# Mixture-of-experts loop: the down product placed one expert later, and expert weights moved in halves

## What was changed

The down product of expert e is issued behind the gate and up products of expert e + 1, and its sum into the tokens behind those of e + 2; ScalarE and VectorE follow the same order. Each slot's weights come in two transfers of 1 MB, each with its own wait on the product that read that half (new semaphores for half products), and TensorE waits for each half on its own. SyncE asks first for both first halves of gate and up, then for both second halves, and for the down weights of the expert before behind them. At the end of a layer the last down product and the sums of the last two experts stand behind the loop.

The diff without the lines that only declare semaphores:

```diff
@@ -590,19 +593,20 @@
 
         def experts_sp(sp, l):
 
-            def load_one(e, par, n, k):
+            def load_half(e, par, n, k, second):
 
                 srcs = [a["moe_w_gate"][l, bass.ds(e, 1)].rearrange("o (p c) n -> (o p) c n", c=NC),
                         a["moe_w_up"][l, bass.ds(e, 1)].rearrange("o (p c) n -> (o p) c n", c=NC),
                         a["moe_w_down"][l, bass.ds(e, 1)].rearrange("o (p c) n -> (o p) c n", c=4)]
-                s = expert_slot(par, k)
+                s, c = expert_slot(par, k), (NC if k < 2 else 4)
+                part = slice(c // 2, c) if second else slice(0, c // 2)
                 if not (isinstance(n, int) and n == 0):
-                    sp.wait_ge(s_up if k < 2 else s_down, EXPERTS * l + e - 1)
-                sp.dma_start(slot_w(s, NC if k < 2 else 4), srcs[k]).then_inc(s_full[s], 16)
-
-            def load_expert(e, par, n):
-                for k in range(3):
-                    load_one(e, par, n, k)
+                    sp.wait_ge((s_up if k < 2 else s_down) if second else (s_uph if k < 2 else s_dnh), EXPERTS * l + e - 1)
+                sp.dma_start(slot_w(s, c)[:, part, :], srcs[k][:, part, :]).then_inc(s_rest[2 * (k // 2) + par] if second else s_full[s], 16)
+
+            def load_one(e, par, n, k):
+                for second in (False, True):
+                    load_half(e, par, n, k, second)
 
             if l == 0:
                 sp.wait_ge(s_yav, 4)
@@ -623,11 +627,20 @@
                 load_one(1, 1, 0, 0)
                 load_one(1, 1, 0, 1)
                 load_one(1, 1, 0, 2)
-            for e in (2, 3):
-                load_expert(e, e % 2, 1)
+            def load_in(e, par, n):
+                for second in (False, True):
+                    for k in range(2):
+                        load_half(e, par, n, k, second)
+
+            load_in(2, 0, 1)
+            load_in(3, 1, 1)
+            load_one(2, 0, 1, 2)
             with sp.Fori(2, EXPERTS // 2) as i:
-                load_expert(2 * i, 0, i)
-                load_expert(2 * i + 1, 1, i)
+                load_in(2 * i, 0, i)
+                load_one(2 * i - 1, 1, i - 1, 2)
+                load_in(2 * i + 1, 1, i)
+                load_one(2 * i, 0, i, 2)
+            load_one(EXPERTS - 1, 1, EXPERTS // 2 - 1, 2)
 
 
         @block.sync
@@ -993,10 +1006,10 @@
                     ins = pe.transpose(XTB[:, TB * c:TB * c + TB], cut[:, c, :], ident[0:TB, 0:TB])
                 return ins
 
-            def mm_in(o_, par, gate_w, up_w):
-
-
-                for c in range(NC):
+            def mm_in(o_, par, gate_w, up_w, lo=0, hi=NC):
+
+
+                for c in range(lo, hi):
                     pe.matmul(o_[0:TB, :], xT[par][:, c, :], gate_w[:, c, :], start=(c == 0), stop=(c == NC - 1))
                     ins = pe.matmul(o_[TB:2 * TB, :], xT[par][:, c, :], up_w[:, c, :], start=(c == 0), stop=(c == NC - 1))
                 return ins
@@ -1008,8 +1021,8 @@
                     ins = pe.transpose(HTB[:, TB * c:TB * c + TB], cut[:, c, :], ident[TB:2 * TB, TB:2 * TB])
                 return ins
 
-            def mm_down(par, w):
-                for c in range(4):
+            def mm_down(par, w, lo=0, hi=4):
+                for c in range(lo, hi):
                     for half in range(2):
                         ins = pe.matmul(YB[TB * half:TB * half + TB, :], hT[par][:, c, :], w[:, c, 512 * half:512 * half + 512], start=(c == 0), stop=(c == 3))
                 return ins
@@ -1040,7 +1053,9 @@
                     pe.wait_ge(s_xr, B + e + 1)
                     if not (isinstance(e, int) and e == 0):
                         pe.wait_ge(s_h, B + e)
-                    mm_in(GU, par, slot_w(expert_slot(par, 0)), slot_w(expert_slot(par, 1))).then_inc(s_up, 1)
+                    mm_in(GU, par, slot_w(expert_slot(par, 0)), slot_w(expert_slot(par, 1)), 0, NC // 2).then_inc(s_uph, 1)
+                    pe.wait_ge(s_rest[par], 32 * (16 * l + n + 1))
+                    mm_in(GU, par, slot_w(expert_slot(par, 0)), slot_w(expert_slot(par, 1)), NC // 2, NC).then_inc(s_up, 1)
 
                 def hidden_turned(e, par):
 
@@ -1056,7 +1071,9 @@
                     pe.wait_ge(s_hr, B + e + 1)
                     if not (isinstance(e, int) and e == 0):
                         pe.wait_ge(s_y0, B + e)
-                    mm_down(par, slot_w(s, 4)).then_inc(s_down, 1)
+                    mm_down(par, slot_w(s, 4), 0, 2).then_inc(s_dnh, 1)
+                    pe.wait_ge(s_rest[2 + par], 16 * (16 * l + n + 1))
+                    mm_down(par, slot_w(s, 4), 2, 4).then_inc(s_down, 1)
 
                 def combine(e, par, tiles):
 
@@ -1069,17 +1086,18 @@
                             pe.wait_ge(s_add, 4 * (B + e) + i - 1)
                         combined(par, i).then_inc(s_cm, 1)
 
-                def step(e, par, n, first=False, last=False):
+                def step(e, par, n, behind=2, last=False):
 
                     gate_up(e, par, n)
+                    if behind == 2:
+                        combine(e - 2, par, (0, 1))
                     if not last:
                         transposed(e + 1, 1 - par, n + 1 if par == 1 else n)
-                    if not first:
-                        combine(e - 1, 1 - par, (0, 1))
+                    if behind >= 1:
+                        down(e - 1, 1 - par, n if par == 1 else n - 1)
                     hidden_turned(e, par)
-                    down(e, par, n)
-                    if not first:
-                        combine(e - 1, 1 - par, (2, 3))
+                    if behind == 2:
+                        combine(e - 2, par, (2, 3))
 
                 pe.wait_ge(s_dg, l + 1)
                 for half in range(2):
@@ -1087,13 +1105,15 @@
                 ins.then_inc(s_sb, 1)
                 pe.wait_ge(s_slot, 4 * l + 4)
                 transposed(0, 0, 0)
-                step(0, 0, 0, first=True)
-                step(1, 1, 0)
+                step(0, 0, 0, behind=0)
+                step(1, 1, 0, behind=1)
                 step(2, 0, 1)
                 with pe.Fori(1, EXPERTS // 2 - 1) as i:
                     step(2 * i + 1, 1, i)
                     step(2 * i + 2, 0, i + 1)
                 step(EXPERTS - 1, 1, EXPERTS // 2 - 1, last=True)
+                down(EXPERTS - 1, 1, EXPERTS // 2 - 1)
+                combine(EXPERTS - 2, 0, range(NT))
                 combine(EXPERTS - 1, 1, range(NT))
 
                 v = s_ov[l]
@@ -1632,9 +1652,10 @@
                             dve.wait_ge(s_add, 4 * (B + e - 1) + i + 1)
                         weighted(e, i).then_inc(s_add, 1)
 
-                def step(e, par, first=False):
-
-                    choices(e, par)
+                def step(e, par, behind=2):
+
+                    if behind >= 1:
+                        choices(e - 1, 1 - par)
                     dve.wait_ge(s_th, B + e + 1)
                     if not (isinstance(e, int) and e <= 1):
                         dve.wait_ge(s_h, B + e - 1)
@@ -1643,20 +1664,25 @@
                     if not (isinstance(e, int) and e <= 1):
                         dve.wait_ge(s_ht, B + e - 1)
                     hidden2(par).then_inc(s_h, 1)
-                    if not first:
-                        added(e - 1, (0, 1))
-                    rest(e, par)
-                    if not first:
-                        added(e - 1, (2, 3))
+                    if behind == 2:
+                        added(e - 2, (0, 1))
+                    if behind >= 1:
+                        rest(e - 1, 1 - par)
+                    if behind == 2:
+                        added(e - 2, (2, 3))
 
                 dve.wait_ge(s_sfb, l + 1)
-                step(0, 0, first=True)
-                step(1, 1)
+                step(0, 0, behind=0)
+                step(1, 1, behind=1)
                 step(2, 0)
                 with dve.Fori(1, EXPERTS // 2 - 1) as i:
                     step(2 * i + 1, 1)
                     step(2 * i + 2, 0)
                 step(EXPERTS - 1, 1)
+                choices(EXPERTS - 1, 1)
+                added(EXPERTS - 2, (0, 1))
+                rest(EXPERTS - 1, 1)
+                added(EXPERTS - 2, (2, 3))
                 added(EXPERTS - 1, range(NT))
                 v = s_ov[l]
                 dve.wait_ge(s_add, 4 * (B + EXPERTS))
@@ -2052,19 +2078,20 @@
                 act.wait_ge(s_sb, l + 1)
                 act.activation(slot_row, bank67.rearrange("p a b -> p (a b)"), ACT.Copy).then_inc(s_sfb, 1)
 
-                def step(e, par, last=False, rows_left=True):
+                def step(e, par, first=False, last=False, rows_left=True):
 
                     tanh(e, par)
                     if not last:
                         xround(e + 1, 1 - par)
                     if rows_left:
                         load_rows(e + 3, 1 - par)
+                    if not first:
+                        eround(e - 1, 1 - par)
                     hround(e, par)
```

(7 more changed lines are left out.)

## The program it belongs to

```python
def expert_block(args):
    xb, e = args
    return (jax.nn.silu(xb @ w_gate[e]) * (xb @ w_up[e])) @ w_down[e]

yp = lax.map(expert_block, (xp.reshape(n_blocks, MOE_BLOCK, D), blk_e)).reshape(P, D)
y = yp[dest] * wt_s[:, None].astype(x.dtype)
return jnp.zeros((n_tok, D), x.dtype).at[tok_s].add(y)
```

## The kernel as it stood

| what | value |
|---|---|
| median of 3 runs (lowest to highest) | 1910.82 us (1906.78 to 1918.79) |
| the profiled execution, its span | 1918.43 us, 1916.8 us |
| TensorE busy | 1703.8 us (89%) |
| VectorE, ScalarE, GpSimd busy | 890.0, 403.6, 167.1 us |
| moved by DMA | 486.22 MB, mean 254 GB/s |
| gate and up weights, from issue to landing, median | 11.0 to 15.6 us |
| down weights, from issue to landing, median | 11.9 and 12.5 us |
| largest lines of the chain that ended last | L1000 24%, L1014 17%, L737 13%, L1022 7% |

### Its profile

How to read it: one execution, slowest core, us unless ns; L and a number is a source line. 1 busy time by engine, 2 the same in 40 slices (tenths; PEclk the granted TensorE clock), 3 DMA queues, 4 the chain that set the end, 5 groups by cost and what they waited for, 6 DMA issues and landing times.

```text
span 1916.8 us, 27850 instructions
## 1 busy us (share of the span) xinstructions
PE 1703.8 (89%) x10904; PEld 946.6 (49%) x10904; DVE 890.0 (46%) x1238; ACT 403.6 (21%) x837; POOL 167.1 (9%) x184
## 2 busy tenths in 40 slices
PE   6997878939999999999979997894999999999996
PEld 5665876614444444444457764661444444443442
DVE  3455434344545444454454456533454444544544
ACT  4632112201111111111132246420111111111111
POOL 4372121210000000000000001101000000000000
PEclk9997989969988889888889999896999888898886
DMA  8620000739999999999631230135999999999971
GB/s 271 244 67 23 4 3 16 285 110 385 388 395 394 391 404 389 385 383 384 254 100 45 88 132 1 45 123 201 389 395 393 402 384 379 389 385 387 377 304 53
DMA packets 67608, 486.22 MB, mean 254 GB/s; under 512 B 17197, under 2 KB 18733, under 8 KB 41070
## 3 DMA queue, kind: packets, MB, share of 16 engines
q1 hardware_dynamic: 54574, 452.06, 60.9%
q10 hardware_dynamic: 10144, 18.16, 3.3%
q0 software_dynamic: 2816, 14.94, 2.0%
HBM read 462.34 MB, written 22.81 MB: 253 GB/s over the span
## 4 chain that ended last, share of the span: by engine, by line
PE 79%; DVE 9%; issue 4%; ACT 3%; POOL 2%; SPq 1%; DMA 1%; DVEq 0%; POOLq 0%; ACTq 0%; PEldq 0%
PE bank_pair L1000 24%; PE bank_pair L1014 17%; PE bank_pair L737 13%; PE bank_pair L1022 7%; PE bank_pair L719 3%; PE bank_pair L993 2%; PE bank_pair L991 2%; PE bank_pair L1006 2%; PE bank_pair L1008 1%; SPq L659 1%; DVE stat L1729 1%; POOL expert_rows L2247 1%; PE bank_pair L1195 1%; DVE x_sb L1606 1%; PE bank_pair L705 1%
## 5 line engine op out<-in xcount | busy, mean ns | idle before, releaser
L1606 DVE SCALAR_TENSOR_TENSOR x_sb<-bank_pair,scratch,x_sb 128x1024 f32<-128x1024 f32 x260 | 321.0, 1277 | 4.0 <-PE bank_pair L1022 1.0
L1000 PE MATMUL bank_pair<-shared_scratch,scratch 128*64 128x512 f32 x528 | 240.6, 610 | 2.3 <-ACT scratch L2004 2.3
L1001 PE MATMUL bank_pair<-shared_scratch,scratch 128*64 128x512 f32 x528 | 240.7, 610 | 0.0
L1001 PE MATMUL bank_pair<-second_slot,scratch 128*64 128x512 f32 x512 | 226.5, 596 | 0.0
L1000 PE MATMUL bank_pair<-first_slot,scratch 128*64 128x512 f32 x512 | 226.5, 595 | 0.0
L1597 DVE TENSOR_TENSOR scratch_r<-bank_pair,scratch_r 128x512 fp32r<-128x512 f32 x65 | 45.0, 692 | 324.5 <-ACT scratch_r L2010 324.5
L1014 PE MATMUL bank_pair<-shared_scratch,small_scratch 128*64 128x512 f32 x528 | 171.1, 806 | 17.2 <-issue 15.6
L1022 PE MATMUL bank_pair<-scratch_r 64*128 64x512 f32 x1040 | 175.2, 421 | 7.7 <-DVE x_sb L1606 6.3
L1014 PE MATMUL bank_pair<-third_slot,small_scratch 128*64 128x512 f32 x512 | 159.7, 779 | 16.6 <-issue 16.6
L1591 DVE SCALAR_TENSOR_TENSOR small_scratch<-small_scratch,bank_pair 64x512 f32<-64x512 f32 x65 | 44.2, 681 | 275.9 <-ACT small_scratch L2001 275.9
L1000 PEld LDWEIGHTS bank_pair<-shared_scratch,scratch 128*64 128x64 f32 x528 | 71.3, 140 | 150.5 <-issue 150.5
(11 more groups left out here) (320 smaller groups left out, 2474.1 us busy)
## 6 DMA issues: line engine op xcount, KB each, us to landing
shared_scratch<-in_moe_w_gate SPq DMA_DIRECT2D x32, 2048.0 KB, 11.0
shared_scratch<-in_moe_w_up SPq DMA_DIRECT2D x32, 2048.0 KB, 15.3
shared_scratch<-in_moe_w_down SPq DMA_DIRECT2D x32, 2048.0 KB, 11.9
third_slot<-in_moe_w_down SPq DMA_DIRECT2D x32, 2048.0 KB, 12.5
first_slot<-in_moe_w_gate SPq DMA_DIRECT2D x32, 2048.0 KB, 11.2
second_slot<-in_moe_w_up SPq DMA_DIRECT2D x32, 2048.0 KB, 15.6
scratch<-expert_rows ACTq DMA_DIRECT2D x64, 256.0 KB, 9.2
first_slot<-in_a_w_in SPq DMA_DIRECT2D x16, 512.0 KB, 10.2
```

Source lines behind the costliest of these rows:

```text
L1000: pe.matmul(o_[0:TB, :], xT[par][:, c, :], gate_w[:, c, :], start=(c == 0), stop=(c == NC - 1))
L1001: ins = pe.matmul(o_[TB:2 * TB, :], xT[par][:, c, :], up_w[:, c, :], start=(c == 0), stop=(c == NC - 1))
L1606: return dve.scalar_tensor_tensor(out=x_sb[:, i, :], in0=bank_pair[2 + i % 2].rearrange("p a b -> p (a b)"), scalar=expert_wts[:, i, bass. ...
```

## Forecast, written ahead of the run

It took TensorE's 17.07 us step and the transfers' 16.85 us as nearly tied, the transfers capping the gain: 34 us in both layers, less about 3 us a layer for the tail, 26 to 30 us gained; 1884 us, range 1866 to 1908.

## Measured

Faster: a run takes 2.8% less time than it did.

The changed kernel takes 1855.62 us (median of 4 runs, 1854.38 to 1858.59) against 1909.86 us for the kernel before in the same comparison: a ratio of 0.9715, with a 95% interval of 0.9684 to 0.9746. It is faster by 54 us. The profiled execution has a span of 1853.3 us; TensorE's mean granted clock in it is 0.945, against 0.899 before.

The account below looks back on a forecast made before the run.

Parts of the forecast that it names:

- its sum: Gains of both layers, less the longer tail and a possible queue cost: 26 to 30 us gained.
- the pace of the weight transfers: Refill of 30 experts in each layer: DMA engines busy all through 505.5 us in layer 0, so 16.85 us each.
- The wait of 0.52 us ahead of each down product goes: TensorE, each expert step: the new order removes this wait, 32 us over both layers if nothing else binds.
- The clock: Down product, granted 0.50: if that drop goes, another 1.7 us per step comes free, but the transfers cap it.
- The strongest way to the other side: Transposes in two places: clock falls at both, step 18.25 us, kernel 1,975 us; slower by over 1% given 0.12.
- The transfers' end near 931 us: Layer 0 weight refills: asked for about 3.5 us earlier, they end near 931 instead of 934.5 us.
- Work behind the last transfer: End of layer 0: 10 to 12 us of work remain behind the refills, last down product ends near 942 us.
- The first request: Start of a layer's refills: asked for a half product, about 3.5 us, earlier.
- The longer tail: End of each layer: four more sums behind the last down product, partly hidden, give back about 3 us a layer.
- Smaller transfers may cost the queue a little: Weight transfer queue: smaller transfers may cost it a little; no size given.

## Afterwards

### Why the prediction was wrong

It forecast 1884 us, 1866 to 1908, and 1855.6 us were measured. The direction was right, but the gain of 54 us is twice the 26 to 30 us that its sum gave. The step that failed is the pace of the weight transfers: it was put at 16.85 us for each expert and is 16.4 to 16.5 us.

**The main cause of the gain** is that TensorE no longer sets the step of an expert. In the kernel before it waited 0.5 us behind the transposes for ScalarE's copy of the hidden block, was then granted half the clock, and took 5.26 us for a down product that takes 3.6 us at full clock: 17.07 us a step. Filling that wait with useless products, and nothing else, took the kernel of before from 1911.8 to 1875.8 us. The opposite was done to a variant of the changed kernel in which all transposes stand in one stretch ahead of the down product (1862.1 us): a wait of 0.47 us for such a copy, put behind that stretch, took it to 1929.7 us. With the wait gone, 16.4 to 16.6 us a step remain, and these are the transfers. The halves then give the rest: with the new order alone the kernel took 1872.3 us, with halves as well 1855.6 us, and with halves alone 1911.2 us, no gain.

**The wait of 0.52 us ahead of each down product goes.** Right, and it goes in full: no wait stands before the down product after. That it was worth 0.52 us a step "if nothing else binds" was too little, because the clock hung on it.

**The clock.** The prediction left open whether the drop of the granted clock to 0.50 in the down product would go. It went, for 5.26 - 3.58 = 1.68 us a step, the 1.7 it named. The page "TensorE: Matmul & The Clock Gate" of the Trainium skill, in its part on HAM oscillation, tells of products behind waits for transfers that start at the low rate each time, and puts the loss at half of the time spent there. This case's trace agrees on the size of the loss: a microsecond of the down product holds four products at 0.50 and eight at 1.00. It differs on the wait: those of the page last 3 to 5 us, and here 0.52 us behind the transposes was enough. The strongest way to the other side was two drops in a step because transposes stand in two places (1,975 us; a step of 18.25 us in all 62 steps would make 1,984). It had the wrong trigger: in the variant with all transposes in one stretch and no wait the clock stayed at 1.00, and so it did in the changed kernel with its two places.

**The transfers' end near 931 us.** This is the step that failed. The prediction took the 505.5 us in which the DMA engines were busy before, 16.85 us for each of 30 experts, for what the transfers need. Over most of the layer it was the pace at which they were asked for. A step of 17.07 us asks for 3 x 2 MB and 256 KB, 6.55 MB or 384 GB/s, and the trace before moves 383 to 386 GB/s in its late stretches, with the DMA engines still shown as busy for 1.00 to 1.01 of the time; in the variant with a wait put in it is 384 GB/s at 1.01 too. A sign was there in the trace before, in two windows and in the median time from issue to landing of up weights (the last number) from 600 to 680 and from 850 to 900 us:

```profile
600.00:700.00 100.00, 96.89 (x464) 43.06 (x462) 48.40 (x54) 13.02 (x24) 0.00 (x0) 0.90 1.01 399
...
800.00:900.00 100.00, 96.88 (x452) 41.85 (x452) 46.08 (x53) 12.42 (x23) 0.00 (x0) 0.90 1.00 385
```

```profile
second_slot<-in_moe_w_up SPq DMA_DIRECT2D x3, 2048.0 KB, 18.1
...
second_slot<-in_moe_w_up SPq DMA_DIRECT2D x1, 2048.0 KB, 14.1
```

At the same pace of 17.07 us a step the queue first moved 399 GB/s and then 385, while the time to land fell from 18.1 to 14.1 us: it served faster than it was asked until it had caught up. Asked without pause, in the changed kernel, it moved 391 GB/s from 430 to 540 us and 400 from 540 to 900. From the first refill request at 427.87 to the last landing near 923.5 us (the last requests are at 906.8 and 908.6 and take about 15 us to land) are about 495.6 us, 16.5 an expert: 9.9 us less than the 505.5 assumed.

**Work behind the last transfer.** The prediction put 10 to 12 us there, the second term that was mis-sized. Measured are about 4.4 us, 923.5 to 927.88: when the last half of the down weights lands, the gate and up products of the last expert and the down product before it are done. That is 6.6 us less a layer. The first request came 4.4 us earlier behind the first gate product (9.96 to 5.58 us), where 3.5 were forecast: 0.9 us. The three terms make 9.9 + 6.6 + 0.9 = 17.4 us in layer 0; the last down product was forecast 522.8 us behind the first gate product (942 less 419.2) and came after 505.6, 17.2 less. In both layers that is 34 us; the median misses the forecast by 28, and the trace before is of an execution 8.6 us above its median. Layer 1 gained about as much as layer 0 (32.2 us with its tail): from the copy ahead of its first gate product to the last product of its main loop it took 1326.45 to 1874.7 = 548.3 us before and 1295.96 to 1813.9 = 518.0 us now, 30.3 less.

**The longer tail**, forecast to give back 3 us a layer. Right: from the last down product to the last sum layer 0 took 959.39 to 968.12 = 8.7 us before and takes 927.88 to 939.05 = 11.2 us now, 2.5 us more.

**Smaller transfers may cost the queue a little.** No such cost was seen. With the new order, halves moved 400 GB/s from 540 to 900 us and whole transfers 397, and the refills of layer 0 took about 495.6 us against 500.2. The variant with halves and all transposes in one stretch moved 397 too, so that the 3 GB/s cannot be put down to the size of the transfers. Of the 11.4 us that halves save in layer 0 beside the order (517.0 to 505.6), 3.3 come from the earlier first request, 4.6 from the transfers, and about 3.5 from less work behind the last landing (8.0 to 4.4). Why the transfers took 4.6 us less was not isolated: requests spread over more moments, and waits of TensorE in shorter pieces behind which the clock did not fall, came together.

### What to carry to other kernels

A wait of half a microsecond can cost four times its length, as here (0.52 us, and 1.68 us by the clock of the product behind it), where it stands next to small products; what the small products add to it was not tested apart. Fill it with work that is ready, even useless work, before judging what the engine needs. And a transfer queue that shows busy all the time is not at its limit for that: compare its rate with what one step asks for, and see whether the time to land grows or shrinks; a falling time to land means room.

### What the runs showed of the hardware

- The granted clock fell behind 0.47 to 0.52 us of idleness next to 2 to 3 us of 64-column transposes, and not behind the transposes alone, nor behind the 1.7 us for which the changed kernel waits between products of 512 columns. In the kernel with the new order alone it fell behind a wait of 2.58 us for a whole transfer (to 0.50, at 702 us), and not behind one of 2.22 us (at 618 us).
- In the kernel before, the same wait left the clock at 1.00 from 460 to 500 us and took it to 0.90 from 540 us on. Why it held in the early steps stays open. The executions of the kernel before go from 1902.6 us (mean clock 0.908) to 1922.8 us (0.888), those of the changed kernel only from 1854.4 to 1858.6 us (all 0.944 or 0.945).
- The share of time in which the DMA engines are shown as busy was 1.01 at 384 GB/s and at 400 GB/s: it does not tell a queue with room from a full one. The page "DMA: Bandwidth & Descriptors" of the Trainium skill, in its table of measured bandwidth, has 425 GB/s for a load of 16 MB, issued from GpSimd, with one core running. The trace of the changed kernel stays under it, at 395 to 400 GB/s from 540 to 900 us and in each 100 us from 1400 to 1800.
- SyncE's instructions that ask for expert weights took 0.33 to 0.58 us in the kernel before, where requests took 7.6 to 22.6 us to land, and 0.33 to 3.0 us in the changed kernel, where they took 26.5 us in the median and up to 29.0. Whether the longer ones cost time was not tested.
